# Double-width column chunks for two of the mixer's input projections, and the joined expert piece's small products moved next to its wide pairs

## The diff under test

Two chunks of v or of i become one double chunk of 512 columns: a unit now holds two row blocks of 512 columns, a matmul moves 512 columns, and a double chunk is four units. It fills three of the four banks (one for each 128 prompt tokens, one for the samples), so the next double starts in the one spare bank and waits for the others. ScalarE empties the first two banks as each is finished, and the samples' sum is made once per double by VectorE. In the joined expert piece the small products up to the last wide pair are collected and set, at most two at a time and transposes first, behind wide pairs only; two fills move to the next wide pair, and one small product of the second double moves from pair 27 to 29.

```diff
-                             COMBINES + ... [(15, "pick2", 0), (19, "pick", 0), (27, "pickn", 0)],
+                             COMBINES_BOTH + ... [(15, "pick2", 0), (19, "pick", 0), (29, "pickn", 0)],
@@ triple_units
+    ready, last = [], WIDE_AT[PAIRS - 1]
+    for i in range(last + 1):
+        ready = sorted(ready + units[i], key=lambda unit: not unit[0].startswith("turn"))
+        units[i] = []
+        if ORDER[i][0] == "wide":
+            units[i] = ready if i == last else ready[:2]
+            ready = ready[len(units[i]):]
-FILLS_N_AT = {NARROW_AT[30]: 0, NARROW_AT[32]: 1}
+FILLS_N_AT = {min(i for i in WIDE_AT.values() if i > NARROW_AT[r]): k for k, r in enumerate((29, 31))}
-        TSUM = at("tsum", [TS, 2, CW], F32, RING + 70656)
+        TSUM = at("tsum", [TS, 2 * CW], F32, RING + 70656)
+        def token_banks(d):
+            return [(3 * d + t) % 4 for t in range(TT)]
@@ load_unit
+                        if p in ("v", "i"):
+                            q, n0 = 2 * (k % 2) + part, c0 + 2 * CW * (k // 2)
+                            src = w[:, 2 * q:2 * q + 2, n0:n0 + 2 * CW]
@@ VectorE
-                def both_halves(c, j, dst):
+                def both_halves(d, dst):
                     see.next(sem("low_moved"))
-                    V.tensor_tensor(dst, TSUM[:, j, :], PS[0:TS, 2 * j + 1, 0:CW], ALU.add).then_inc(psum_out, 1)
+                    V.tensor_tensor(dst, TSUM[:, :], PS[0:TS, token_banks(d)[2], :], ALU.add).then_inc(psum_out, 1)
-                    both_halves(c, k % 2, TSUM[:, k % 2, :])
+                    if k % 2:
+                        both_halves(k // 2, TSUM[:, :])
@@ ScalarE
-                        act.wait_ge(unit_used, ENDS[c])
-                        A.activation(dst[:, 0:2, s], PS[:, 2 * j, :].rearrange("p (t n) -> p t n", t=2), func)
-                        A.activation(TSUM[:, j, :], PS[TS:P, 2 * j + 1, 0:CW], ACT.Copy).then_inc(sem("low_moved"), 1)
+                        if k % 2:
+                            first, second, both = token_banks(d)
+                            act.wait_ge(sem("tile_done"), 8 * l + 2 * d + 1)
+                            A.activation(dst[:, 0, s], PS[:, first, :], func).then_inc(psum_out, 1)
+                            act.wait_ge(sem("tile_done"), 8 * l + 2 * d + 2)
+                            A.activation(dst[:, 1, s], PS[:, second, :], func)
+                            act.wait_ge(unit_used, ENDS[c])
+                            A.activation(TSUM[:, :], PS[TS:P, both, :], ACT.Copy).then_inc(sem("low_moved"), 1)
@@ TensorE, tokens(): one(c, d, k)
+                    for part in range(2):
+                        q, u = 2 * (k % 2) + part, PLACE[c, part]
+                        ks = (2 * q, 2 * q + 1)
+                        pe.wait_ge(hi_made, BEFORE[u] + 1)
+                        for t in range(TT):
+                            if q == 0:
+                                pe.wait_ge(psum_out, c - (1, 1, 0)[t] if d == 0 else c - (2, 1, 0)[t])
+                            for k_ in ks:
+                                ...   # t < 2: high and low tokens with the high weights, 512 columns each; t == 2: the samples
                         lo_ready(c, part)
+                        for t in range(TT):
+                            for k_ in ks:
+                                ...   # the low weights, 512 columns each
+                            if q == 3 and t < 2:
+                                ins.then_inc(sem("tile_done"), 1)
```

More of the change, by code:

```diff
@@ L84 @@
 PLACES_BOTH = [(11, "place", 0), (12, "place2", 0)]
+COMBINES_BOTH = COMBINES
 SIDE_ONE, J_ONE = side_units([4 * t + 5 for t in range(TURNS)],
-                             COMBINES + TURNS_BOTH + PLACES_BOTH + [(15, "pick2", 0), (19, "pick", 0)], J_FIRST)
+                             COMBINES_BOTH + TURNS_BOTH + PLACES_BOTH + [(15, "pick2", 0), (19, "pick", 0)], J_FIRST)
 SIDE_TWO, J_TWO = side_units([4 * t + 5 for t in range(TURNS)],
-                             COMBINES + TURNS_BOTH + PLACES_BOTH + [(15, "pick2", 0), (19, "pick", 0), (27, "pickn", 0)],
+                             COMBINES_BOTH + TURNS_BOTH + PLACES_BOTH + [(15, "pick2", 0), (19, "pick", 0), (29, "pickn", 0)],
                              J_ONE)
@@ L691, in load_unit @@
                         w, c0 = wide[l, p]
-                        src = w[:, 4 * part:4 * part + 4, c0 + k * CW:c0 + (k + 1) * CW]
+                        if p in ("v", "i"):
+                            q, n0 = 2 * (k % 2) + part, c0 + 2 * CW * (k // 2)
+                            src = w[:, 2 * q:2 * q + 2, n0:n0 + 2 * CW]
+                        else:
+                            src = w[:, 4 * part:4 * part + 4, c0 + k * CW:c0 + (k + 1) * CW]
                 if n >= RAW_UNITS:
@@ L1248, in _ @@
                     c = BASE[l, "i"] + k
-                    both_halves(c, k % 2, IT[0:TS, 2, k * CW:(k + 1) * CW])
+                    if k % 2:
+                        both_halves(2 + k // 2, IT[0:TS, 2, (k - 1) * CW:(k + 1) * CW])
                     after(c)
                     if k == 0:
-                        dve.wait_ge(sem("v_made"), 4 * (l + 1))
+                        dve.wait_ge(sem("v_made"), 2 * (l + 1))
                         for h in range(2):
@@ L2085, in token_major, with one @@
                 def token_major(dst, func):
-                    def one(c, j, n):
+                    def one(c, d, k):
                         hi_until(BEFORE[PLACE[c, 0]] + 1 + HI_UNITS)
-                        act.wait_ge(unit_used, ENDS[c])
-                        s = slice(n * CW, (n + 1) * CW)
-                        A.activation(dst[:, 0:2, s], PS[:, 2 * j, :].rearrange("p (t n) -> p t n", t=2), func)
-                        A.activation(TSUM[:, j, :], PS[TS:P, 2 * j + 1, 0:CW], ACT.Copy).then_inc(sem("low_moved"), 1)
+                        s = slice((k - 1) * CW, (k + 1) * CW)
+                        if k % 2:
+                            first, second, both = token_banks(d)
[5 more added lines that the diff above has]
+                            A.activation(TSUM[:, :], PS[TS:P, both, :], ACT.Copy).then_inc(sem("low_moved"), 1)
                         hi_next(c)
-                        if func is ACT.Gelu:
+                        if k % 2 and func is ACT.Gelu:
                             act.wait_ge(psum_out, c + 1)
-                            A.activation(dst[0:TS, 2, s], TSUM[:, j, :], func).then_inc(sem("v_made"), 1)
+                            A.activation(dst[0:TS, 2, s], TSUM[:, :], func).then_inc(sem("v_made"), 1)
                     return one
@@ L2102, in _ @@
                         mixed_tiles(k - 1)
-                    token_major(VT, ACT.Gelu)(BASE[l, "v"] + k, k % 2, k)
+                    token_major(VT, ACT.Gelu)(BASE[l, "v"] + k, k // 2, k)
                 for k in range(4):
                     c = BASE[l, "i"] + k
-                    token_major(IT, ACT.Copy)(c, k % 2, k)
+                    token_major(IT, ACT.Copy)(c, 2 + k // 2, k)
                     if k == 0:
@@ L2723, in tokens, with one, both @@
             def tokens(parts, l):
[L2725 to L2730, removed]
-                    for part in range(2):
[L2733 to L2743, removed]
+                def one(c, d, k):
+                    out_ = [PS[:, bank, :] for bank in token_banks(d)]
+                    def both(k_):
+                        return XS[:, k_].rearrange("p two t -> p (two t)")
+                    for part in range(2):
+                        q, u = 2 * (k % 2) + part, PLACE[c, part]
+                        ks = (2 * q, 2 * q + 1)
+                        pe.wait_ge(hi_made, BEFORE[u] + 1)
+                        w = WHI[:, BEFORE[u] % HI_UNITS, :], WLO[:, u % RAW_UNITS, :]
+                        for t in range(TT):
+                            if q == 0:
+                                pe.wait_ge(psum_out, c - (1, 1, 0)[t] if d == 0 else c - (2, 1, 0)[t])
+                            for k_ in ks:
+                                s, x0 = slice(k_ % 2 * 2 * CW, (k_ % 2 + 1) * 2 * CW), k_ * T + t * P
+                                if t == 2:
+                                    M.matmul(out_[2], both(k_), w[0][:, s], start=(k_ == 0), stop=False, skip_group_check=True)
+                                    continue
+                                M.matmul(out_[t], parts[0][:, x0:x0 + P], w[0][:, s], start=(k_ == 0), stop=False,
+                                         skip_group_check=True)
+                                M.matmul(out_[t], parts[1][:, x0:x0 + P], w[0][:, s], start=False, stop=False,
+                                         skip_group_check=True)
@@ L2744, in one @@
                         lo_ready(c, part)
                         for t in range(TT):
[L2746 to L2749, removed]
+                            for k_ in ks:
+                                s, x0 = slice(k_ % 2 * 2 * CW, (k_ % 2 + 1) * 2 * CW), k_ * T + t * P
```

(7 more changed lines are left out.)

## The computation

```python
def _mixer(h, ...):
    z = h @ w_in                                  # 1024 -> 8192 columns
    u, v, q, f, i, g, ga, gb = jnp.split(z, points, axis=-1)     # 1024 columns each
    u = gelu(u);  v = _layernorm(gelu(v), gm_ln_w, gm_ln_b)
    a = u * _spatial_gate(v, gm_ws, gm_bs)
    ...
    o, s_new = _hgrn2(silu(q), logf(f), i, s0)    # gated linear recurrence
    ...
def _moe(h, ...):                                 # layer 1: 8 experts, the best 2 of each token
    for e in range(N_EXPERTS):
        out = out + combine[..., e:e + 1] * _swiglu(h, w_gate[e], w_up[e], w_down[e])
```

## Baseline

| what | value |
|---|---|
| median of the runs | 1912.07 us |
| profiled execution, its own time / span in the trace | 1914.33 us / 1912.4 us |
| TensorE busy, whole span | 1861.3 us (97%) |
| VectorE / ScalarE busy, whole span | 958.0 us (50%) / 746.5 us (39%) |
| mean granted TensorE clock | 0.996 |
| v and i of layer 0, 94 to 168 us: TensorE / VectorE / ScalarE busy | 71.56 / 53.32 / 29.61 of 74 us |
| the same in layer 1, 790 to 870 us | 77.61 / 62.96 / 32.07 of 80 us |
| joined expert piece, 1650 to 1700 us: TensorE busy, DMA share | 50.00 of 50 us, 0.92 |

### Profiler output for the unedited kernel

How to read it: one execution, slowest core, us unless ns; L and a number is a source line. 1 busy time by engine, 2 the same in 40 slices (tenths; PEclk the granted TensorE clock), 3 DMA queues, 4 the chain that set the end, 5 groups by cost and what they waited for, 6 DMA issues and landing times.

```text
span 1912.4 us, 30604 instructions
## 1 busy us (share of the span) xinstructions
PE 1861.3 (97%) x12528; PEld 1453.3 (76%) x12528; DVE 958.0 (50%) x1315; ACT 746.5 (39%) x929; POOL 130.8 (7%) x173
## 2 busy tenths in 40 slices
PE   7999999999999999999999999999999999999997
PEld 5999999997999988999999974356655655555443
DVE  5477554556444445576545643355555544333333
ACT  4434334435334344343334442234444434233322
POOL 1400002400000004000014010000000000000000
PEclk9999999999999999999999999999999999999999
DMA  9735456672665645533566739999999999899996
GB/s 353 236 119 162 141 165 181 193 272 92 198 210 182 235 128 166 155 111 116 165 199 201 243 127 407 398 395 392 407 401 398 393 409 374 306 330 358 353 322 216
DMA packets 265682, 488.13 MB, mean 255 GB/s; under 512 B 16951, under 2 KB 161465, under 8 KB 265538
## 3 DMA queue, kind: packets, MB, share of 16 engines
q1 hardware_dynamic: 256128, 458.02, 68.0%
q0 software_dynamic: 9392, 28.05, 4.9%
q10 hardware_dynamic: 18, 0.04, 0.0%
HBM read 473.45 MB, written 12.59 MB: 254 GB/s over the span
## 4 chain that ended last, share of the span: by engine, by line
PE 80%; DMA 9%; DVE 6%; ACT 2%; issue 2%; POOL 1%; SPq 0%; DVEq 0%; ACTq 0%; POOLq 0%
PE ps L2660 12%; PE ps L2661 12%; PE ps L2715 10%; PE ps L3452 6%; DMA mraw<-in_w_exp_down 5%; PE ps L2739 3%; PE ps L3345 3%; PE ps L3461 3%; PE ps L3604 2%; PE ps L2748 2%; PE ps L2631 2%; DMA mraw<-in_w_exp_up 2%; PE ps L3497 2%; PE ps L3373 2%; PE ps L3498 2%
## 5 line engine op out<-in xcount | busy, mean ns | idle before, releaser
L861 DVE TENSOR_TENSOR wlo<-raw,whi 128x1024 fp32r<-128x1024 f32 x244 | 289.0, 1212 | 306.9 <-ACT whi L1927 306.1
L2660 PE MATMUL ps<-h1h,whi 128*128 128x320 f32 x1248 | 384.3, 320 | 6.9 <-DVE h1l L968 3.9
L2661 PE MATMUL ps<-h1l,whi 128*128 128x320 f32 x1248 | 370.0, 309 | 0.0
L1927 ACT ACTIVATE whi<-raw 128x1024 fp32r<-128x1024 f32 x244 | 248.1, 1046 | 126.3 <-PE ps L3085 44.8
L2660 PEld LDWEIGHTS ps<-h1h,whi 128*128 128x128 f32 x1248 | 234.5, 188 | 23.0 <-issue 17.1
L2661 PEld LDWEIGHTS ps<-h1l,whi 128*128 128x128 f32 x1248 | 234.8, 188 | 0.0
L1501 DVE TENSOR_TENSOR mhi<-mraw,mhi 128x2048 fp32r<-128x2048 f32 (+1 forms) x70 | 151.9, 2170 | 138.9 <-ACT mhi L2234 131.7
L2715 PE MATMUL ps<-h1h,wlo 128*128 128x320 f32 x1200 | 201.4, 310 | 0.0
L2715 PEld LDWEIGHTS ps<-h1h,wlo 128*128 128x128 f32 x1200 | 181.7, 188 | 0.8 <-issue 0.8
L2234 ACT ACTIVATE mhi<-mraw 128x2048 fp32r<-128x2048 f32 (+1 forms) x70 | 127.1, 1816 | 133.1 <-DMA mraw<-in_w_exp_up 75.9
L1732 DVE TENSOR_TENSOR mhi<-mraw,mhi 128x2048 fp32r<-128x2048 f32 (+1 forms) x35 | 75.9, 2168 | 116.4 <-PE ps L3503 108.3
(11 more groups left out here) (533 smaller groups left out, 3064.1 us busy)
## 6 DMA issues: line engine op xcount, KB each, us to landing
mraw<-in_w_exp_down SPq DMA_DIRECT2D x176, 512.0 KB, 10.3
raw<-in_w_in SPq DMA_DIRECT2D x128, 512.0 KB, 3.9
mraw<-in_w_exp_gate SPq DMA_DIRECT2D x123, 512.0 KB, 8.7
mraw<-in_w_exp_up SPq DMA_DIRECT2D x123, 512.0 KB, 10.3
raw<-in_w_ada SPq DMA_DIRECT2D x56, 512.0 KB, 3.8
mraw<-in_w_exp_gate SPq DMA_DIRECT2D x59, 384.0 KB, 6.3
mraw<-in_w_exp_up SPq DMA_DIRECT2D x59, 384.0 KB, 7.9
pause<-in_w_ada SPq DMA_DIRECT2D x32, 512.0 KB, 7.3
```

Source lines behind the costliest of these rows:

```text
L861: V.tensor_tensor(WLO[:, u % RAW_UNITS, 0:w], RAW[:, u % RAW_UNITS, 0:w], WHI[:, h % HI_UNITS, 0:w].bitcast(F32), ALU.subtract).then_inc(l ...
L1927: A.activation(WHI[:, h % HI_UNITS, 0:w], RAW[:, u % RAW_UNITS, 0:w], ACT.Copy).then_inc(hi_made, 1)
L2660: M.matmul(out_, w, v[0], start=start, stop=False, skip_group_check=True)
L2661: M.matmul(out_, w, v[1], start=False, stop=False, skip_group_check=True)
```

## A guess before measuring

TensorE was taken to bound v, i and the joined piece. A net 2 to 3 us from the double chunks and 2.5 to 3 us from the joined piece made about 5 us less: 1907.3 us, range 1903 to 1911.

## Measured

The edit saved 0.60% of the run time.

The changed kernel takes 1900.32 us (median of four runs, 1898.50 to 1902.06) against 1912.06 us for the kernel before in the same comparison: 11.7 us less, a ratio of 0.9940 with a 95% interval of 0.9923 to 0.9957. The forecast was 1907.3 us, with a range that began at 1903.

A forecast was written before the change was run, and what follows sets the result against it.

The forecast's parts named there:

- What bounds the piece: Joined expert piece: TensorE is busy all of a 50 us stretch, so only shortening its own stream or its waits counts.
- the price of a moved block: Joined piece: about 27 small products move from narrow to wide pairs, 0.1 us or a little more each, 2.5 to 3 us.
- The double chunks: v and i: 512 matmuls of 512 columns replace 1024 of 256; net gain 2 to 3 us.
- gross gain of 4 to 5 us: v and i: 0.24 us for two 256-column matmuls less 0.23 for one of 512, times 512.
- 1 us where TensorE waits for the recurrence's operands: Second half of v: where the recurrence's chain binds, shorter matmuls only lengthen the wait, giving back 1 us.
- 1 us in waits for the samples' sums: Double chunks, one spare bank: a double waits for the previous samples' sum, about 0.5 us a layer, 1 us in all.
- The way to the slower side: Six inner bank handovers cost 1 us each and delayed transposes stall narrow down products: about 1915 us; slower given 0.07.

## Looking back

### Why the prediction named the right side and too small a gain

**Main cause.** The kernel became 11.7 us faster, and most of it comes from the joined expert piece, which went from 306.4 to 296.5 us in the trace. There, small products with 128-column weights used to stand behind narrow pairs, that is between matmuls with 64-column weights. Each such block made TensorE leave the 64-column form and come back, and that costs 0.30 us beside the block's own work: 27 extra blocks of two transposes that nobody waits for cost 7.9 us more behind narrow pairs (1913.91 us) than behind wide pairs (1905.98 us), whose last matmuls have 128-column weights; that is 0.29 us each. The change took away 27 such places (25 blocks of products and two fills): 27 x 0.30 = 8.1 of the 9.9 us.

Most of the rest can be found too. In 14 of the 27 places the block began with products that combine tokens, of 320 columns each, and these cost 0.35 us. An example, in the kernel before:

```profile
1599.39 1.94 PE L3452 MATMUL ps<-mraw,xefn 128*64 128x512 f32 x8
1601.26 0.42 PE L3190 MATMUL ps<-pts,yeh 128*128 128x320 f32 x1
1601.51 0.31 PE L3191 MATMUL ps<-pts,yel 128*128 128x320 f32 x1
1601.66 0.31 PE L3192 MATMUL ps<-pts,y 128*128 128x320 f32 x1
1601.90 1.94 PE L3452 MATMUL ps<-mraw,xefn 128*64 128x512 f32 x8
```

The second product starts 0.25 us after the first, not 0.15 as the third does after the second. That is 0.10 us late, where a transpose is 0.06 late: about 0.6 us more over the 14 places. Another 0.9 us is a wait for expert weights that fell from 1.1 to 0.2 us. About 0.3 us of the piece was not traced to single places.

The Trainium skill, page "TensorEngine Tiling (Array Packing)", section "Tiling Modes", says that a change of the tiling mode drains TensorE. The trace agrees, in what it can show: the start after the last 64-column pair comes 0.10 us late, and in the joined piece the price appears where 64- and 128-column weights meet. A transpose behind the 128-column matmuls of a wide pair starts after the same 0.23 us as another such matmul would (four matmuls from 1654.07 to 1654.98). The profile names the two forms, `128*64` and `128*128`, and no modes, and the page gives no price; the 0.30 us is from this kernel.

**What bounds the piece: right.** TensorE was taken as busy without a gap in the joined piece, so that what shortens its stream comes out whole. With only the double chunks changed, and the old joined piece, the kernel took 1909.18 us against 1912.59 before; with both parts changed it took 1900.32, so the rest of the gain is the piece's.

**The step that failed: the price of a moved block.** The prediction put "0.1 us or a little more per product moved, 2.5 to 3 us in all" for 27 products. The count was right, the price was three times too small: 0.30 us measured. It was read from two places on the way into a block (a transpose group of 0.59 against 0.53 us, a narrow pair of 1.86 against 1.77 us). Even these two add up to 0.15 us, which would have been 4 us for 27. The way back was left out. The switch from the last product to the next narrow pair (0.09 us) was not counted, although a wide pair pays its own switch to the narrow pair anyway and a block behind it only takes that switch over. And the two narrow pairs that were compared both stood behind a block, so both held the slow first pair (0.05 us) and the difference hid it. A direct test was at hand in the trace before: two narrow pairs in a row against two with a block between.

**The double chunks: right in kind, close in size.** The forecast was a gross gain of 4 to 5 us, of which 2 are given back: 1 us where TensorE waits for the recurrence's operands from VectorE and ScalarE, so that this chain sets the pace, and 1 us in waits for the samples' sums, which VectorE makes of a bank before TensorE may fill it again. Gross, a unit of i went from 3.84 to 3.63 us, so 0.21 us times 32 units is 6.7 us: the 0.23 us that was put for a matmul of 512 columns is 0.227 in v and i, and a difference of 0.24 and 0.23 is sensitive to that.

Given back was about 2.4 us, in two places. In the second half of v the recurrence's chain does set the pace: from the start of the first level's products to the start of the third's, layer 0 took 24.37 us before (115.47 to 139.84) and takes 24.28 now (114.74 to 139.02), although four units stand between them, which would save 0.8 us. With about the same in layer 1, 1.5 us of the gross gain went there. TensorE's wait for the samples' sum at the second double of v, 0.5 us by starts, lies inside this stretch, so it isn't a loss beside it. Of the chain's two steps, the one in which VectorE makes the double's sum got longer (12.06 to 12.31 us), and the one without a sum got shorter (12.31 to 11.97). The other place is the wait in i of layer 1, 0.9 us by starts.

The trace shows 4.0 us in all, about 0.3 less than these terms give. The double chunks timed alone gave 3.4 us, with an interval from 1.1 to 5.0, which doesn't tell that from the 2 to 3 forecast.

**The way to the slower side did not come.** Handovers of banks at 1 us each and late transposes were named as the danger. Of the six handovers, three show a wait, of 0.5, 0.5 and 0.9 us by starts, and in the joined piece no new wait appears.

### What to carry to other kernels

Where matmuls of narrow weights (64 columns, two side by side) and of full-width weights (128 columns) alternate, price the whole excursion, out and back: compare a stretch without the block to one with it, not single rows. Gather full-width odds and ends next to work that is full width already; on a TensorE that never idles, each excursion saved here was 0.3 us. Doubling the columns of a matmul saves only its fixed part (twice 0.120 less 0.227, so 0.013 us here), so count matmuls before restructuring banks for it.

### What was not expected of the hardware

A block between two narrow pairs costs 0.30 us even when nobody waits for it, and the profile counts all of that as busy time: with the same extra blocks the piece takes 301.8 us when they stand behind wide pairs and 309.9 us behind narrow ones, and TensorE's idle time in it stays below 1 us in both. The same small products behind full-width matmuls start with no delay, 0.23 us after the last one, although the kernel declares the operands of those matmuls in another number format. Busy time can hide a wait as well: the wait for the samples' sum in i of layer 1 shows as 0.61 us of idle time, and by the starts around it it cost 0.9.
